# Feed-forward: gate and up by seven half-size block products on two thirds of the tokens, one block of DFF per turn

## The edit

Block 0 is computed as before, in six groups of 24 matmuls. Blocks 1 to 21 are handled one per turn (20 turns in the loop and one behind it). For the first two thirds of the tokens the model dimension is cut into two halves: the weights are a 2 x 2 matrix of half-size blocks (two halves of the model dimension; gate and up), the activations another (two halves of the model dimension; the two thirds). Their product is computed in Strassen's form (the variant with 15 sums) by seven products of 12 matmuls each in place of eight. The last third stays plain, with four groups of 12. The sums of activations, T1 to T4, are made once per layer ahead of the turns (GpSimd and VectorE) and split; T1 takes the place of the middle third's first half, which only block 0 reads as it was. GpSimd makes the four sums of weights of each block. ScalarE now writes the high parts of the weights, GpSimd the low parts, in units of 512 columns. The partial sums are accumulated in PSUM where two products can share a bank, else copied and added by ScalarE and VectorE in pieces of 384 columns. Between two groups of products stands one down tile of the block before (9 matmuls, one block of DFF only), always in banks 5 to 7; VectorE adds each to `H` before the next may start. The tail behind the last turn takes the last two blocks' down products third by third as before.

```diff
--- before
+++ after
...
-    TURNS = HB // 2
+    TURNS = HB - 1
...
-        TURN = lambda g: [("gate", g, 0, (B, 6 * g - 5)), ("down", g - 1, 0, (A, 6 * g - 4)), ("down", g - 1, 1, (B, 6 * g - 4)),
-                          ("up", g, 0, (A, 6 * g - 3)), ("gate", g, 1, (A, 6 * g + 1)), ("up", g, 1, (A, 6 * g + 1))]
-        FIRST = [("gate", 0, 0, None), ("up", 0, 0, None), ("gate", 0, 1, None), ("up", 0, 1, (A, 1))]
-        LAST = [("down", TURNS - 1, 0, (B, 6 * TURNS - 5)), ("down", TURNS - 1, 1, (A, 6 * TURNS - 4))]
...
+        UNIT_SOURCE = {1: mem.raw[:, A11, :], 2: mem.sums[:, 1, :], 3: mem.sums[:, 0, :], 4: mem.raw[:, A12, :],
+                       5: mem.raw[:, A11, :], 6: mem.raw[:, A21, :], 7: mem.raw[:, A22, :], 8: mem.raw[:, A12, :]}
+        unit = lambda i: mem.ring[:, U_AT[(i - 1) % 4]]
+        unit_d = lambda q: mem.ring[:, D_AT[q]]
+        def x(rows, third):
+            return tuple(mem.xs[:, part, 4 * rows:4 * rows + 4, third * CW:(third + 1) * CW] for part in range(2))
+        B11, B21, B22, B13, B23, T1 = x(0, 0), x(1, 0), x(1, 1), x(0, 2), x(1, 2), x(0, 1)
+        T2, T3, T4 = (mem.xt[:, 0], mem.xt[:, 1]), (mem.xt[:, 2], mem.xt[:, 5]), (mem.xt[:, 4], mem.xt[:, 3])
+        T1F, T2F, T3F, T4F = mem.xtf[:, 4], mem.x11, mem.xtf[:, 5], mem.xtf[:, 3]
+        s1, s17, hf = mem.s1, mem.s17, mem.hf
+        third = lambda ap, c: ap[:, c * CW:(c + 1) * CW]
+        bank = lambda b: mem.ps[:, b, 0:CW]
...
+            def value(j, operand, to):
+                pool.tensor_tensor(to, operand[0].bitcast(F32), operand[1].bitcast(F32), ALU.add).then_inc(xf_ready, 1)
+            def sums(g):
+                hold(pool, pool_passed, raw_in[A21], 16 * g)
+                hold(pool, pool_passed, raw_in[A22], 16 * g)
+                pool.tensor_tensor(mem.sums[:, 0, :], mem.raw[:, A21, :], mem.raw[:, A22, :], ALU.add).then_inc(sum_ready, 1)
+                hold(pool, pool_passed, raw_in[A11], 16 * g)
+                hold(pool, pool_passed, sum_ready, 4 * g - 3)
+                pool.tensor_tensor(mem.sums[:, 1, :], mem.sums[:, 0, :], mem.raw[:, A11, :], ALU.subtract).then_inc(sum_ready, 1)
+            def third_sum(g):
+                hold(pool, pool_passed, u_lo, 8 * g - 7)
+                pool.tensor_tensor(mem.raw[:, A11, :], mem.raw[:, A11, :], mem.raw[:, A21, :], ALU.subtract).then_inc(sum_ready, 1)
+            def fourth_sum(g):
+                hold(pool, pool_passed, u_lo, 8 * g - 4)
+                pool.tensor_tensor(mem.raw[:, A12, :], mem.raw[:, A12, :], mem.sums[:, 1, :], ALU.subtract).then_inc(sum_ready, 1)
+            def low(i, g):
+                hold(pool, pool_passed, u_hi, 8 * g - 8 + i)
+                w = unit(i)
+                pool.tensor_tensor(w[:, 1, :], UNIT_SOURCE[i], w[:, 0, :].bitcast(F32), ALU.subtract).then_inc(u_lo, 1)
...
+            value(1, B22, mem.xtf[:, 5])
+            value(2, x(0, 1), mem.xtf[:, 4])
+            value(3, B11, mem.x11)
+            sums(1)
+            low(1, 1)
+            value(4, B21, mem.xtf[:, 3])
+            low(2, 1)
+            low(3, 1)
+            low(4, 1)
+            low_down(0, 1)
+            third_sum(1)
+            low_x(3, T3F, T3)
+            low_down(1, 1)
+            fourth_sum(1)
+            low_x(4, T4F, T4)
             with pool.Fori(1, TURNS) as g:
-                chain = Chain(pool, pool_chain, 6 * g - 4, 1)
-                for j, (_, _, _, used) in enumerate(TURN(g)):
-                    split((j + 1 + SHIFT) % 3, 2 * g + (j - 4) // 3 + 1, used, chain)
-            chain = Chain(pool, pool_chain, 6 * TURNS - 4, 1)
-            for j, (_, _, _, used) in enumerate(LAST):
-                split((j + 1 + SHIFT) % 3, 2 * TURNS + (j - 4) // 3 + 1, used, chain)
+                for i in (5, 6, 7, 8):
+                    low(i, g)
+                low_down(0, g + 1)
+                low(1, g + 1)
+                sums(g + 1)
+                for i in (2, 3, 4):
+                    low(i, g + 1)
+                third_sum(g + 1)
+                fourth_sum(g + 1)
+                low_down(1, g + 1)
+            for i in (5, 6, 7, 8):
+                low(i, TURNS)
+            for q in range(2):
+                low_down(q, TURNS + 1, unit(q + 1))
             if layer == 0:
-                split(0, 2 * TURNS, None, chain, mem.wsplit_next[:, 1])
-                split(1, 2 * TURNS, (B, 6 * TURNS - 4), chain, mem.wsplit_next[:, 0])
+                chain = Chain(pool, next_hi)
+                for n, (j, free) in enumerate(((1, 8 * TURNS - 1), (0, 8 * TURNS))):
+                    w = mem.wsplit_next[:, j]
+                    frm = mem.raw[:, 2 * j:2 * j + 2, :].rearrange("p s n -> p (s n)")
+                    pool.wait_ge(next_in[j], 16)
+                    pool.wait_ge(u_done, free)
+                    chain.link(pool.tensor_scalar(w[:, 0, :], frm, 1.0, None, ALU.mult))
+                    pool.tensor_tensor(w[:, 1, :], frm, w[:, 0, :].bitcast(F32), ALU.subtract).then_inc(next_split, 1)
...
+            def product(b, w, operand, first):
+                for k in range(4):
+                    for a, (part, xpart) in enumerate(PASSES):
+                        last = pe.matmul(bank(b), w[:, part, k * P:(k + 1) * P], operand[xpart][:, k, :],
+                                         start=(first and k == 0 and a == 0), stop=(k == 3 and a == 2), skip_group_check=not first)
+                return last
+            def down_tile(k, g):
+                if k == 0:
+                    pe.wait_ge(hid_ready, g)
+                if k in (0, 4):
+                    pe.wait_ge(d_lo, 2 * g - 1 + k // 4)
+                pe.wait_ge(added, 8 * g - 7 + k)
+                w = unit_d(k // 4)
+                for a, (part, xpart) in enumerate(PASSES):
+                    for c in range(3):
+                        last = pe.matmul(bank(DOWN + c), w[:, part, (k % 4) * P:(k % 4 + 1) * P], third(mem.hid[:, xpart, :], c), start=(a == 0), stop=(a == 2))
+                last.then_inc(down_done, 1)
+            def turn(g, downs):
+                def begin(i):
+                    pe.wait_ge(u_lo, 8 * g - 8 + i)
+                begin(1)
+                pe.wait_ge(silu1_ready, g)
+                product(SA, unit(1), B11, True)
+                pe.wait_ge(silu3_ready, g)
+                product(TG, unit(1), B13, True).then_inc(u_done, 1)
+                downs(0, g)
+                begin(2)
+                pe.wait_ge(t12_lo, 2)
+                pe.wait_ge(c21_ready, g)
+                product(SB, unit(2), T2, True).then_inc(u_done, 1)
+                downs(1, g)
+                begin(3)
+                pe.wait_ge(c12_ready, g)
+                product(SC, unit(3), T1, True).then_inc(u_done, 1)
+                downs(2, g)
+                begin(4)
+                pe.wait_ge(s1_ready, g)
+                product(SA, unit(4), B21, False)
+                product(TG, unit(4), B23, False).then_inc(u_done, 1)
+                downs(3, g)
+                begin(5)
+                pe.wait_ge(t34_lo, 1)
+                pe.wait_ge(s16_ready, g)
+                product(SB, unit(5), T3, False).then_inc(u_done, 1)
+                downs(4, g)
+                begin(6)
+                pe.wait_ge(h3_ready, g)
+                product(TU, unit(6), B13, True).then_inc(u_done, 1)
+                downs(5, g)
+                begin(7)
+                pe.wait_ge(t34_lo, 2)
+                pe.wait_ge(s17_ready, g)
+                product(SB, unit(7), T4, False)
+                product(TU, unit(7), B23, False).then_inc(u_done, 1)
+                downs(6, g)
+                begin(8)
+                pe.wait_ge(c22_ready, g)
+                product(SC, unit(8), B22, False).then_inc(u_done, 1)
+                downs(7, g)
+            plain_third(gate_tile, 0, 0)
+            plain_third(gate_tile, 1, 1)
             norm.sums(pe, 2)
...
-            hidden(2, (2 + SHIFT) % 3, A, 2)
-            hidden(3, (3 + SHIFT) % 3, B, 2)
+            plain_third(up_tile, 4, 1).then_inc(b12_read, 1)
+            plain_third(gate_tile, 2, 2).then_inc(gate_done, 1)
+            plain_third(up_tile, 5, 2).then_inc(up_done, 1)
             with pe.Fori(1, TURNS) as g:
...
+                turn(g, down_tile)
+            turn(TURNS, lambda k, g: None)
+            pe.wait_ge(added, 8 * TURNS - 7)
+            pe.wait_ge(h3_ready, TURNS + 1)
+            pe.wait_ge(d_lo, 2 * TURNS + 2)
+            pe.wait_ge(hid_ready, TURNS)
+            blocks = ((D_AT, mem.hid), (U_AT, mem.hid_last))
             for n in range(3 * KB):
                 c, k = divmod(n, KB)
...
+            def turn(g, last):
+                act.wait_ge(u_done, 8 * g - 7)
+                act.wait_ge(h1_ready, g)
+                act.copy(s1, bank(SA)).then_inc(s1_ready, 1)
+                high(5, g, 8 * g - 7)
+                high(6, g, 8 * g - 6)
+                high(7, g, 8 * g - 5)
+                act.wait_ge(u_done, 8 * g - 4)
```

(176 more changed lines are left out.)

155 lines of the change are left out of this document (69 added, 86 removed).

## The program it belongs to

```python
# D_MODEL = 1024, D_FF = 2816, DEPTH = 2, tokens: 1024 of x_prompt and 8 * 16 of x_sample = 1152
def swiglu_ffn(x, w_gu, w_down):
    gate, up = jnp.split(x @ w_gu, 2, axis=-1)
    return (jax.nn.silu(gate) * up) @ w_down

def reference(...):
    ...
    for layer in range(DEPTH):
        ...  # layer 0: RWKV-7 time mixing, layer 1: chunked band attention
        hp = hp + yp
        hs = hs + ys
        hp = hp + swiglu_ffn(rms_norm(hp, norm_ffn[layer]), w_gu[layer], w_down[layer])
        hs = hs + swiglu_ffn(rms_norm(hs, norm_ffn[layer]), w_gu[layer], w_down[layer])
    ...
```

## The kernel as it stood

| what | value |
|---|---|
| median of 3 runs | 3776.21 us (3773.9 to 3783.36) |
| span of the profiled execution | 3779.8 us |
| mean granted TensorE clock | 0.978 |
| PE busy | 3536.0 us, 94% |
| of that gate and up matmuls in the loops and block 1 (L2023) | 1051.9 us, x6048 |
| of that down matmuls in the loops (L2036) | 502.4 us, x2880 |
| DVE, ACT, POOL busy | 1281.8, 1000.1, 1655.2 us |
| weight splits on POOL (L1988, L1989) | 2.775 and 2.662 us each, x130 each |

### Its profile

How to read it: one execution, slowest core, us unless ns; L and a number is a source line. 1 busy time by engine, 2 the same in 40 slices (tenths; PEclk the granted TensorE clock), 3 DMA queues, 4 the chain that set the end, 5 groups by cost and what they waited for, 6 DMA issues and landing times. The chain is left out here.

```text
span 3779.8 us, 83258 instructions
## 1 busy us (share of the span) xinstructions
PE 3536.0 (94%) x35070; PEld 3279.3 (87%) x35070; DVE 1281.8 (34%) x2477; ACT 1000.1 (26%) x2041; POOL 1655.2 (44%) x1182
## 2 busy tenths in 40 slices
PE   8999788988887999999999899999979999999997
PEld 7999677777767999999999877777769999999997
DVE  6211566667752422212221422222233212221223
ACT  5221445454431200000000344444442100000003
POOL 5443454555535343544354434343344444354434
PEclk9999899999998999999999999999989999999999
DMA  4422201111104111111111332333331111111111
GB/s 151 144 89 83 65 18 47 40 36 43 29 27 162 40 40 39 44 44 40 38 47 36 101 90 85 90 93 89 101 111 34 45 45 39 39 44 44 39 38 56
DMA packets 294638, 234.93 MB, mean 62 GB/s; under 512 B 32147, under 2 KB 274083, under 8 KB 293462
## 3 DMA queue, kind: packets, MB, share of 16 engines
q1 hardware_dynamic: 290786, 216.55, 18.8%
q10 hardware_dynamic: 3572, 14.33, 0.9%
HBM read 188.28 MB, written 47.80 MB: 62 GB/s over the span
## 5 line engine op out<-in xcount | busy, mean ns | idle before, releaser
L2023 PE MATMUL ps<-xs,work 128*128 128x384 f32 x6048 | 1051.9, 334 | 0.0
L2023 PEld LDWEIGHTS ps<-xs,work 128*128 128x128 f32 x6048 | 1048.6, 188 | 0.0
L1988 POOL TENSOR_SCALAR work<-work 128x1024 fp32r<-128x1024 f32 x130 | 360.8, 2775 | 937.4 <-PE ps L2036 394.5
L2036 PE MATMUL ps<-work,work 128*128 128x384 f32 x2880 | 502.4, 334 | 0.0
L2036 PEld LDWEIGHTS ps<-work,work 128*128 128x128 f32 x2880 | 499.5, 188 | 0.0
L1214 PE MATMUL ps<-arena 64*64 64x64 f32 (+2 forms) x8800 | 427.0, 236 | 51.8 <-DVE arena L1640 15.5
L1214 PEld LDWEIGHTS ps<-arena 64*64 64x64 f32 x8800 | 321.2, 135 | 88.1 <-issue 36.3
L2141 DVE TENSOR_TENSOR H<-ps,H 128x1152 f32<-128x1152 f32 x160 | 217.2, 1358 | 479.8 <-PE ps L2036 479.8
L2514 PE MATMUL ps<-xs,work 128*128 128x384 f32 x1656 | 376.0, 358 | 2.6 <-POOL work L2452 2.6
L1989 POOL TENSOR_TENSOR work<-work,work 128x1024 fp32r<-128x1024 f32 x130 | 346.1, 2662 | 10.9
L587 PE MATMUL ps<-mixed,wsplit_mix 128*128 128x384 f32 x1872 | 336.5, 342 | 11.6 <-DVE mixed L799 11.2
(11 more groups left out here) (262 smaller groups left out, 4428.2 us busy)
## 6 DMA issues: line engine op xcount, KB each, us to landing
work<-in_ffn_w_gu SPq DMA_DIRECT2D x88, 512.0 KB, 3.8
work<-in_ffn_w_down SPq DMA_DIRECT2D x44, 512.0 KB, 3.3
work<-in_cache_v SPq DMA_DIRECT2D x64, 256.0 KB, 3.9
work<-in_cache_k SPq DMA_DIRECT2D x64, 256.0 KB, 2.9
rkv_scratch<-lora ACTq DMA_DIRECT2D x24, 576.0 KB, 2.8
stage_mix<-in_rwkv_w_rkv SPq DMA_DIRECT2D x24, 512.0 KB, 4.0
work<-in_attn_w_qkv SPq DMA_DIRECT2D x24, 512.0 KB, 4.2
h_scratch<-H SPq DMA_DIRECT2D x2, 4608.0 KB, 14.2
```

The source lines that it names most:

```text
L1988: chain.link(pool.tensor_scalar(w[:, 0, :], mem.stage3[:, slot, :], 1.0, None, ALU.mult))
L2023: last = pe.matmul(ps3[:, c, 0:CW], w[:, part, k * P:(k + 1) * P], mem.xs[:, xpart, k, c * CW:(c + 1) * CW], start=(k == 0 and a == 0), st ...
L2036: last = pe.matmul(BANKS[bank][:, c, 0:CW], mem.wsplit3[:, slots[b], part, k * P:(k + 1) * P], mem.hid[:, b, xpart, c * CW:(c + 1) * CW], ...
```

## A guess before measuring

TensorE was taken to bound the feed-forward. From 3776 us, 87 less for fewer matmuls, plus 16 for heads and 2 for stalls in turns, gave 3707 us; predicted 3706 us, range 3685 to 3745.

## Timing with the edit

Change in run time: -0.36%.

The kernel after takes 3766.98 us (median of 6 runs, 3765.53 to 3767.68) against 3780.82 us of the kernel before in the same comparison (median of 6, 3773.9 to 3783.36). The ratio is 0.9964, 95% interval 0.9952 to 0.9975: faster by 0.36%, about 14 us, where 70 us were forecast. The profiled execution spans 3765.0 us at a mean granted TensorE clock of 0.97.

A forecast was written before the change was run, and what follows sets the result against it.

The forecast's parts named there:

- what comes back: Losses set against the 87 us gain: +16 us in two layers' heads, 0 for the tails together, +2 us in turns.
- 504 matmuls less at 173.3 ns, 87 us: Feed-forward gate and up: 144 matmuls per block fall to 132, for 21 blocks in two layers, -87 us.
- VectorE's add ends within the 12 matmuls between two down tiles: In each turn: at least 12 matmuls, 2.08 us, stand between two down tiles, and VectorE adds in 1.36 us.
- stalls in turns cost 2 us in all: In the loop: only short stalls of TensorE expected, +2 us.
- The chain behind the last product: In a turn: chain sum, silu, multiply, copy and low part take about 4.6 us, behind 33 TensorE matmuls of 5.7 us.
- a way to lose over 2 us a turn to waits on VectorE: Rival: slack fails in each of 40 turns; at 2.5 us a turn, about 3800 us; chance of slower 0.05.
- VectorE is busy 17 us and GpSimd 19 us a turn, and both fit 35.4: In a turn: busy times of about 17 and 19 us fit within TensorE's 204 x 173.3 ns = 35.4 us.
- The head costs 8 us a layer: Ahead of turn 1: second product and first down tile wait some 5 us, slower matmuls follow; +8 us a layer, +16.
- VectorE's sums at 1.8 us each: In the head: VectorE makes T1 to T4, 1536 columns, about 1.8 us each, before block 0's multiply.
- A stall also slows what follows: On TensorE in the head: matmuls behind a stall run slower, 9 in 3.25 us after 2.59 idle.
- The tails give nothing together: Behind the last turn: stall of 3.5 us shrinks to about 1, but GpSimd reaches the next norm later; together 0.

## Afterwards

### Why the prediction was wrong

The change was forecast to save 70 us (3706 us), and it saved 14 (ratio 0.9964). The direction and the arithmetic of the gain were right. The step that failed is the price of what comes back: the forecast gave 16 us for the two heads (the stretch ahead of the first turn) and 2 us for stalls in turns, and the traces show 46.9 and 24. The main reason is one: VectorE's durations were taken from places where GpSimd's reads did not hold it up.

**Main cause.** A VectorE operation with two operands in SBUF is held up while a GpSimd operation that reads SBUF is running, and the change puts such pairs onto the path of TensorE in both heads and in every turn. With GpSimd's activation sums replaced by memsets, which read nothing, the two heads became 27.3 us shorter and the kernel went from 0.9964 to 0.9871 of before. With one GpSimd operation started 1.6 us later, out of the multiply's way, it went to 0.9886, and a turn from 35.97 to 35.38 us. That is about 51 us (27.3 in the heads, 24 in 40 turns) of the 56 by which the saving fell short. Both edits, with VectorE's sums T1 to T4 left out as well, gave 0.9797, that is 77 of the 87 us; since the products need these sums, the last part of it shows what they cost and not what could be saved.

Point by point:

- *504 matmuls less at 173.3 ns, 87 us.* Right. Products that accumulate 12 matmuls in one bank run at the old rate (24 in 4.16 us from start to start), and without its stall a turn takes 35.38 us, where 204 x 173.3 ns is 35.35.
- *VectorE's add ends within the 12 matmuls between two down tiles; stalls in turns cost 2 us in all.* Wrong, mis-sized: 24 us. Seven of the eight down tiles start in time. Ahead of the add for the eighth stand three small operations on VectorE, which the forecast left out of this gap. By themselves they cost nothing; but the last of them, the multiply of two SBUF operands, took 1.64 us in place of 0.55, since GpSimd had begun a weight unit's low part 0.07 us earlier. The add behind it came late, and TensorE lost 0.6 us in each of 40 turns. With that operation out of the way the add ended 0.5 us before the down tile began: the slack was there (0.7 us by the forecast's own rows), but smaller than one GpSimd operation of 1.3 us. The chain behind the last product, with 1.1 us of slack by the forecast, never made TensorE wait. The forecast also named a way to lose over 2 us a turn to waits on VectorE: the right place, at several times the price.
- *VectorE is busy 17 us and GpSimd 19 us a turn, and both fit 35.4.* Right as sums (16.7 and 19.4 us by the window from 1400 to 1500 us), and no help: the loss comes from when two operations meet, and a sum of busy time does not show it.
- *The head costs 8 us a layer.* Wrong, mis-sized: 22.8 and 24.1 us, 46.9 together. Three parts. First, a stall that the forecast did not have at all: GpSimd's three activation sums (10.99 us) ran beside the norm's adds, of which six took 11.3 us and not 4.5, so that TensorE waited 7.29 us for the norm's sum. Second, the forecast put VectorE's sums at 1.8 us each; alone they take 1.75, but beside GpSimd one took 2.66 and one 4.88. With memsets the first took 2.67, since a weight unit's low part still stood beside it, and the second 2.72. The first stall and the second sum are most of the 27.3 us that the memsets took away. Third, the order of the queues, which the forecast had on VectorE but not on ScalarE: silu of block 0 stands behind the high parts of T1 and T2 and a function table load of 1.28 us. Leaving out the four sums took the wait for silu from 6.25 to 0.79 us and another 11.4 us from the two heads. What is left, 8 us for both, is in the main the wait for `hid` (2.90 us) and those 0.79 us, in each.
- *A stall also slows what follows.* Right, and at work here: from 1276 to 1284 us the granted clock is 1.00, in the 6 us of idle time 0.61, and in 1291.5 to 1299 us, behind it, 0.66, between the two levels of 1.2 and 2.4 GHz. 24 matmuls took 6.09 us there and 4.41 in the kernel with the memsets, which doesn't have the stall.
- *The tails give nothing together.* Nearly right: -3 us. Layer 0's took 1.6 us more, since the stall for `hid` fell from 3.50 to 0.82 us but TensorE then waited 3.78 us for the next norm, whose adds GpSimd began later; layer 1's took 4.4 less.

The windows of the kernel after (length; busy us and count of PE, of its weight loads, of DVE, ACT and POOL; then the granted clock, DMA share, GB/s):

```profile
1276.00:1284.00 8.00, 8.00 (x48) 7.94 (x46) 6.65 (x3) 2.08 (x5) 8.00 (x3) 1.00 0.64 197
1285.00:1291.00 6.00, 0.00 (x0) 0.00 (x0) 5.58 (x5) 1.57 (x3) 4.58 (x3) 0.61 0.00 0
1291.50:1299.00 7.50, 7.45 (x32) 7.45 (x33) 0.34 (x2) 0.21 (x1) 0.00 (x0) 0.66 0.01 2
```

In the first two lines VectorE looks busy (third pair of numbers: 6.65 of 8 us with 3 operations, 5.58 of 6 with 5). It is mostly held: the hold-up is inside the instruction's own duration and appears in no list of waits. The sign of it is one operation of one size with two durations. The kernel before had that sign as well: of six equal adds in its head five took 0.56 us and one, beside a weight split of GpSimd, 1.21.

This is what the Trainium skill states on "SBUF — State Buffer", in "Who interferes with whom": a VectorE instruction with two SBUF inputs contends with a GpSimd instruction that reads SBUF, not with one that only writes it, and one with at most one SBUF input (outside certain fast modes) does not contend. The traces here agree on all three: 1.64 against 0.55 us beside a reading operation, 0.56 us beside a memset, 1.36 us unchanged for the add with one PSUM operand. The Trainium skill adds on "SBUF — State Buffer", in "SBUF: two separate sides", that whichever of the two starts first holds the shared ports for its whole instruction and the other blocks. The multiply that began 0.07 us behind GpSimd and ended 0.42 us after it agrees with that. The 1.21 us add of the kernel before does not agree in full: the weight split beside it ran from 1277.12 to 1279.95 us, the add was done at 1278.63, and the next add, inside the same split, took 0.56 us.

What stays open: which part of the 27.3 us belongs to the norm's adds and which to the sums T1 to T4 was not separated; by the traces of layer 0 the stall for the norm's sum with the slow matmuls behind it is about 9.7 us and the rest 3.5. Why the add beside the weight split of the kernel before was held for only part of it is open too.

### What to carry to other kernels

When work is moved to GpSimd, list every VectorE operation with both operands in SBUF that can run at the same time, and price it with one whole GpSimd operation on top; slack of a chain has to be larger than that, or the order must keep the two apart. Look in the trace at hand for one operation of one size with two durations. Moving one GpSimd operation of 1.3 us by 1.6 us was worth over 20 us here, since it stood in a loop body that TensorE bounds. And in a loop that saves 2 us a turn, a one-time preparation of 20 us per phase is half the gain: walk through the head queue by queue, in the order in which each engine is given its work.

### What the runs showed of the hardware

The hold-up was not an even share. GpSimd's low part that started 0.07 us ahead of the multiply took 1.29 us, as it does elsewhere (1.30), and only the multiply was stretched, from 0.55 to 1.64 us. When GpSimd came second, it was the one stretched: with the activation sums replaced by memsets, a low part of 512 columns started 0.19 us behind a VectorE sum with two SBUF inputs and took 2.71 us in place of 1.3, while the sum kept its 1.75 us. Six chained adds of 384 columns took 4.5 us in the kernel before, with one of them held once, and 11.3 us in the kernel after: the first two took 3.18 and 3.60 us and ended 0.41 and 0.42 us behind GpSimd's second and third operation of 1536 columns. A memset of 1536 columns on GpSimd took 1.35 us and held up nothing.
